# First loads in a new order, and 19 more tile transposes moved from TensorE to DMA, in a hybrid decoder layer

## The diff under test

At the start x of the first group goes ahead of the constants, x of the second group follows on the same queue, and the other loads are released by earlier ones or by norm steps; half the steps that split the bias rows run on ScalarE; the norms of groups 5 to 8 and of FFN sets 2 to 5 are turned by DMA transposes, with the gain multiplied in place afterwards; w_pg comes in two halves. The model's issue cost of a GpSimd DMA is 0.6 instead of 0.9, and one buffer is aligned to 32 bytes. The table MOVES has other numbers all over and thus another order of instructions everywhere; its text is left out.

```diff
@@ -747,7 +747,7 @@
             run = min(list(out.ap)[-1][1], list(in_.ap)[-1][1]) * 4
             if "transpose" in kw:
                 nb = run = 2048
-            o = P.add(eng, (out, in_, kw), [in_], [out], 0.9 if eng == "pool" else 0.06, dma=True, nbytes=nb,
+            o = P.add(eng, (out, in_, kw), [in_], [out], 0.6 if eng == "pool" else 0.06, dma=True, nbytes=nb,
                       after=after)
             o.rate = nb / 1.2 if "transpose" in kw else 330e3 if run >= 4096 and _dsize(out.dtype) == 2 else 350e3 if run >= 8192 else 335e3 if run >= 4096 else 280e3 if run >= 2048 else 230e3 if run >= 512 else 160e3 if run >= 256 else 60e3 if run >= 128 else 10e3
             return o
@@ -859,6 +859,7 @@
         BSR = A.bf(2 * 512, ("p (y t) -> p y t", dict(y=2)))
         BL = A.bf(512)
         SELB = A.bf(16)
+        A.off = (A.off + 31) // 32 * 32
         AT[3] = A.bf(8 * 256, k8(8))
         AT[0] = A.bf(8 * 256, k8(8))
         UT[3] = A.bf(4 * 256, h4)
@@ -949,10 +950,13 @@
             sl, t = grp[0]["slot"], grp[0]
             o_ = H_OFF // 4 + sl * DM
             if one:
+                r = []
                 for j in range(2):
-                    q = dma(AR[:, o_ + DM * j:o_ + DM * (j + 1)], xp[t["i"] // 2][:, DM * j:DM * (j + 1)], eng)
-                    q.rate = min(q.rate, 250e3 if eng == "sp" else 1e9)
-                return
+                    r.append(dma(AR[:, o_ + DM * j:o_ + DM * (j + 1)], xp[t["i"] // 2][:, DM * j:DM * (j + 1)], eng,
+                                 after=af))
+                if grp is GROUPS[0]:
+                    r[0].rate = 650e3
+                return r
             dma(AR[:, o_:o_ + DM * len(grp)], xs if t["ty"] else xp[t["i"] // 2], eng, after=af)
 
         rp = AR[0:9, NUM[0].offset:NUM[0].offset + 1024].rearrange("p (a n) -> p a n", a=2)
@@ -960,11 +964,11 @@
         def thirds(p, out, mcol):
             q = QTD[0].rearrange("p j t -> p (j t)")
             c1, r1, c2 = q[0:9, 0:512], QCSS.rearrange("p h e -> p (h e)")[0:9, 0:512], q[0:9, 512:1024]
-            cp("dve", c1, p)
+            cp("act", c1, p)
             tt("dve", r1, p, c1, ALU.subtract)
-            cp("dve", c2, r1)
+            cp("act", c2, r1)
             tt("dve", r1, r1, c2, ALU.subtract)
-            ts("dve", r1, r1, CPK[0:9, mcol + 2:mcol + 3], ALU.mult)
+            act(r1, r1, AF.Copy, scale=CPK[0:9, mcol + 2:mcol + 3])
             stt("dve", r1, c2, CPK[0:9, mcol + 1:mcol + 2], r1, ALU.mult, ALU.add)
             stt("dve", out, c1, CPK[0:9, mcol:mcol + 1], r1, ALU.mult, ALU.add)
 
@@ -973,18 +977,11 @@
 
         P.tag = "start"
         memset("dve", ONEB[:], 1.0)
+        x0 = load_x(GROUPS[0], one=True)
         dma(CPK[:, 0:192], cpk[:, 0:192])
-        load_x(GROUPS[0], one=True)
-        dma(WU2[0].rearrange("p k n -> p (k n)"), w_u2[0], eng="pool")
-        load_x(GROUPS[1], eng="pool", one=True)
-        dma(WU2[1].rearrange("p k n -> p (k n)"), w_u2[1], eng="pool")
-        load_x(GROUPS[2], eng="pool", one=True)
-        load_x(GROUPS[3], eng="pool")
-        dma(CPK[:, 192:512], cpk[:, 192:512], eng="pool")
-        ws_load(0, BIG[0], "pool")
-        dma(rp, rpk[:, 0:2, :], eng="pool")
-        dma(GROW, gln[0].partition_broadcast(128), eng="pool")
-        load_win("v")
+        load_x(GROUPS[1], one=True)
+        for hp in range(2):
+            dma(WU2[hp].rearrange("p k n -> p (k n)"), w_u2[hp], eng="pool", after=x0[:1])
         act(SMALL[:, 0, 0:1], ONEB[:, 0:1], AF.Square)
         P.warm = cp("dve", IDB[:], IDF).idx
         memset("dve", BSR, 0.0)
@@ -1005,9 +1002,6 @@
             memset("dve", v_[:, :, 128:129], 1.0)
         ts("dve", GN[:, G_MLG:G_MLG + 4], GN[:, G_MLG:G_MLG + 4], 0.5, ALU.mult)
         ts("dve", GBI[32:64, 1:2], GBI[32:64, 1:2], -1.0, ALU.mult)
-        wgc = CPK[:, 448:512].rearrange("p (k c) -> p k c", k=8)
-        for c_ in (0, 4):
-            cp("dve", WGT[:, :, 8 * c_:8 * c_ + 4], wgc[:, :, c_:c_ + 4])
         oh = GSM[0][:, 0:4]
         tt("dve", oh, IDF[:, 0:4], IDF[:, 32:36], ALU.add)
         tt("dve", oh, oh, IDF[:, 64:68], ALU.add)
@@ -1037,6 +1031,8 @@
             o_ = act(abf, hsrc, AF.Copy, scale=rs) if eng == "act" else ts("dve", abf, hsrc, rs, ALU.mult)
             if xbar:
                 dma(dst, abf, transpose=True)
+                if goff is not None:
+                    tt("dve", dst, dst, GN[:, goff:goff + 8].unsqueeze(2).to_broadcast([128, 8, 128]), ALU.mult)
                 return o_
             p = psb("N")
             trs([(p[:, kc * 128:(kc + 1) * 128], abf[:, kc * 128:(kc + 1) * 128], IDB[:]) for kc in range(8)])
@@ -1066,7 +1062,7 @@
             nops = []
             for j, t in enumerate(GROUPS[gi]):
                 nops.append(norm_T(t["n"], 0, Hs(t), AB[t["n"] % 2], AT[gi % NAT][:, :, j * 128:(j + 1) * 128], G_MIX,
-                                   eng="dve" if gi < 4 else "act"))
+                                   eng="dve" if gi < 4 else "act", xbar=gi > 4))
             return nops
 
         def stage_U(gi):
@@ -1427,13 +1423,27 @@
             P.tag = f"N{gi}"
             nops[gi] = stage_N(gi)
             if gi == 0:
+                P.tag = "start"
+                load_x(GROUPS[2], nops[0][1:], "pool", one=True)
+                P.tag = "V0"
+                late = [P.ops[-3]]
+                load_win("v", after=late)
+                dma(CPK[:, 192:512], cpk[:, 192:512], eng="pool", after=late)
+                ws_load(0, BIG[0], "pool", late)
+                dma(rp, rpk[:, 0:2, :], eng="pool", after=late)
+                dma(GROW, gln[0].partition_broadcast(128), eng="pool", after=late)
+                P.tag = "G0"
+                wgc = CPK[:, 448:512].rearrange("p (k c) -> p k c", k=8)
+                for c_ in (0, 4):
+                    cp("dve", WGT[:, :, 8 * c_:8 * c_ + 4], wgc[:, :, c_:c_ + 4])
                 P.tag = "V0"
                 thirds(rp[:, 0, :], BL[0:9, :], 58)
                 mix_consts(0, BIG[0], BIG[1][:, 0, :])
                 bias_rows(0, rp[:, 1, :])
-                load_win("m", after=nops[0][:1])
             if gi == 1:
-                load_win("oqk", after=nops[1][:1])
+                load_x(GROUPS[3], nops[1][:1], "pool")
+                load_win("m", after=nops[1][:1])
+                load_win("oqk", after=nops[1][1:])
                 load_wout(nops[1])
             P.tag = f"U{gi}"
             stage_U(gi)
@@ -1472,7 +1482,7 @@
         def norm_B(k):
             P.tag = f"BN{k}"
             for j, t in enumerate(TG[k]):
-                norm_T(t["n"], 44, Hs(t), AB[t["n"] % 2], A2T[k][:, :, j * 128:(j + 1) * 128], G_FFN)
+                norm_T(t["n"], 44, Hs(t), AB[t["n"] % 2], A2T[k][:, :, j * 128:(j + 1) * 128], G_FFN, xbar=k > 1)
 
         norm_B(0)
         norm_B(1)
@@ -1499,7 +1509,8 @@
             if qd + 2 < 4:
                 load_q(qd + 2)
             if qd == 2:
-                dma(WG, w_pg, eng="pool")
+                for hf in range(2):
+                    dma(WG[:, hf * 4:hf * 4 + 4, :], w_pg[:, hf * 4:hf * 4 + 4, :], eng="pool").rate = 250e3
                 dma(WP, w_pp, eng="pool")
                 for kc in range(8):
                     ts("dve", WG[:, kc, :], WG[:, kc, :], GN[:, G_PLE + kc:G_PLE + kc + 1], ALU.mult)
```

More of the change, by code:

```diff
@@ L585 @@
 MOVES = """
[L586 to L614, removed]
+B0 -569  B1/pe 15.2  B1 55.2  B2/pe 70.2  B2 52.7  B3/pe 31.8  B3 36.9  C/pe 13.2  C/dve 106.1  G0 -74.9
@@ new lines @@
+G2/dve -13.1  G2 -22  G3 -13.4  G4/pe 11.5  G4/act 31.6  G4 -25.1  G5/dve 2.2  G6/dve 47.4  G6 -39.7  G8/dve -15.3
+G8 16.9  M0/act -52  M0 -48.5  M1/pe -7.4  M1/dve 19.4  M1 -14.6  M2/pe -3.2  M2 -14.5  M3/pe 19.2  M3/dve 4.9
+M3/pool 2  M4/pe -41.2  M4 41.4  M5 -83.3  M6/pe -5.1  M6 -1.3  M7/pe 10.5  M7/act 5.8  M7/dve 6.5  M7 18.5
+M8/pe -18.6  M8/act 36.3  M8 10.7  N1/dve 2.2  N1 30.7  N2 22.1  N4 -8.2  P0/act -7.4  P0 -83.9  P1/pe -2.9
+P1 -15.8  P2/pe 22.8  P2 -20.1  P3/pe 21.6  P3 -40.7  P4/pe 0.8  P4 4.6  P5 -10.5  P6/pe -3.3  P6 -7.2  P7/pe -7.8
@@ new lines @@
+P7/act -16.5  P7 37.8  P8 59  SU/pe -15.2  SU 187.8  U3/pe -27.2  U3 17.7  U8 -4.8  V1/pe -13.9  V1 28  V2/pe -15.5
+V2/dve -26.5  V2 15  V3/pe -33.1  V3 33.3  V4 -12.6  V5/pe -18.8  V5/act 21  V5 -31.6  V6 56  V7/pe -33.8  V7 -13.5
+V8 175  #52 -2.7  #54 -4.2  #55 -0.4  #72 11.6  #101 -9.3  #119 -8.9  #120 -4  #144 22.6  #153 -5.2  #158 -11.1
+#179 -21.3  #184 -6.5  #190 -20.8  #226 15.9  #235 -6.5  #237 -14.5  #261 -12.6  #275 -34.8  #294 -1.1  #295 -0.2
+#310 4.8  #312 8.4  #316 1.8  #324 18  #332 14  #337 -10.2  #340 -3.2  #343 -6.5  #357 -11.6  #358 -19.4  #389 7.2
@@ new lines @@
+#415 14.6  #416 4.4  #426 -2.8  #427 -12  #432 -7.5  #443 9.1  #479 20.9  #494 -7.3  #501 1.5  #504 -4.4  #506 -7.7
+#537 -13.7  #563 -5.2  #582 -2.8  #585 -8.3  #586 5.1  #591 14.5  #592 -25.8  #593 16.4  #602 -8.9  #635 45.4
+#636 14.5  #661 4.8  #669 25.7  #675 12.9  #681 10.4  #696 -26.3  #732 32.4  #747 -8.5  #755 5.6  #756 4.6
```

(15 more changed lines are left out.)

## The program it belongs to

```
def _layer(h, pe, state, ...):
    a = rmsnorm(h, norm_mix)
    z = a @ w_in                        # 1024 -> 3080
    u, vg, q, k, vm, o, zi, zf = split(z)
    u = gelu(u);  vg = layernorm(gelu(vg), gm_ln_g, gm_ln_b)
    y_gm = u * (tril(w_s) @ vg + b_s)   # chunks of 128 tokens, 4 heads
    hm, state = mlstm(q, k, vm, zi + b_i, log_sigmoid(zf + b_f), state)
    y_ml = sigmoid(o) * rmsnorm(hm)
    h = h + concat([y_gm, y_ml]) @ w_out
    h = h + square(relu(rmsnorm(h, norm_ffn) @ w_up)) @ w_down    # 1024 -> 4096 -> 1024
    h = h + sigmoid(rmsnorm(h, norm_ple) @ w_ple_gate) * (pe @ w_ple_proj)
    return h, state, vg
y = rmsnorm(h, norm_final)
```

## Where the time went without the edit

| | before |
|---|---|
| time, median of 3 | 894.06 us (893.78 to 896.02) |
| profiled execution, time | 895.13 us |
| its span, slowest core | 893.6 us (cores 885.9 to 893.6) |
| granted TensorE clock of the cores | 0.992 to 0.997 |
| PE busy | 871.0 us (97%) |
| VectorE, ScalarE, GpSimd busy | 540.9, 395.2, 206.7 us |
| chain that ended last | PE 91%, DMA 4% (load of w_pg 3%, x 1%) |
| DMA transposes | 32, 3.1 us from issue to landing (median) |
| DMA share of the stretches 300 to 350, 350 to 375, 375 to 400 us | 0.86, 0.75, 0.18 |

### Its profile

The page is one execution under the profiler, slowest core; times in us unless marked ns, Lnnn a source line. Parts: engine busy times, 40 slices in busy tenths (PEclk is TensorE's granted clock), DMA queues, the critical chain, the costliest instruction groups (busy, mean ns, idle before and its releaser), DMA issues.

```text
span 893.6 us, 17044 instructions; the slowest of 8 cores (885.9 to 893.6 us)
## 1 busy us (share of the span) xinstructions
PE 871.0 (97%) x5846; PEld 524.6 (59%) x5846; DVE 540.9 (61%) x1089; ACT 395.2 (44%) x769; POOL 206.7 (23%) x313
## 2 busy tenths in 40 slices
PE   5999999999999999999999999999999989999995
PEld 2677776777776755555555556555555535454552
DVE  4789776587776885555445555354554436565565
ACT  2577564866577655341111112211121226455454
POOL 5245322525333442110001101000001002232121
PEclk9999999999999999999999999999999999999998
DMA  8995322016042489700174111760016512442322
GB/s 195 201 185 97 119 72 95 15 16 150 3 58 40 64 180 173 151 3 1 25 118 96 47 48 67 123 95 25 27 28 114 91 31 57 123 120 73 99 74 88
DMA packets 46742, 75.60 MB, mean 85 GB/s; under 512 B 23052, under 2 KB 25360, under 8 KB 45378
## 3 DMA queue, kind: packets, MB, share of 16 engines
q0 software_dynamic: 13920, 33.76, 24.3%
q1 hardware_dynamic: 32738, 40.77, 15.1%
HBM read 81.23 MB, written 18.12 MB: 111 GB/s over the span
## 4 chain that ended last, share of the span: by engine, by line
PE 91%; DMA 4%; DVE 1%; issue 1%; ACT 1%; POOL 1%; POOLq 0%; SPq 0%; ACTq 0%; DVEq 0%
PE pb L252 91%; DMA AR<-w_pg 3%; DMA AR<-xp 1%; DVE AR L252 1%; ACT AR L252 1%; POOL SMALL L252 1%; SPq L276 0%; POOLq L283 0%; ACTq L235 0%; DVEq L235 0%; POOLq L235 0%; DVE SMALL L252 0%
## 5 line engine op out<-in xcount | busy, mean ns | idle before, releaser
L252 PE MATMUL pb<-AR 128*128 128x256 bf16 (+5 forms) x5280 | 839.0, 319 | 3.6 <-DVE AR L252 3.4
L252 PEld LDWEIGHTS pb<-AR 128*128 128x128 bf16 (+1 forms) x5280 | 487.4, 98 | 330.5 <-issue 11.7
L252 ACT ACTIVATE AR<-pb 128x384 f32<-128x384 f32 (+5 forms) x356 | 172.1, 494 | 380.4 <-PE pb L252 318.3
L252 DVE TENSOR_TENSOR AR<-AR,pb 128x512 f32<-128x512 f32 (+3 forms) x226 | 132.6, 591 | 128.7 <-PE pb L252 127.7
L252 DVE TENSOR_TENSOR AR<-AR 128x384 bf16<-128x384 f32 (+7 forms) x257 | 129.6, 506 | 104.0 <-ACT AR L252 100.3
L252 ACT ACTIVATE AR<-AR 128x1024 bf16<-128x1024 f32 (+6 forms) x172 | 110.7, 676 | 76.8 <-DVE AR L252 49.2
L252 POOL TENSOR_SCALAR SMALL<-SMALL 128x1 f32<-128x1 f32 x84 | 29.4, 350 | 273.6 <-ACT AR L252 241.6
L252 POOL TENSOR_TENSOR SMALL<-SMALL,NEGH 128x1 f32<-128x1 f32 (+1 forms) x102 | 70.0, 688 | 35.6 <-DVE SMALL L252 23.7
L252 ACT ACTIVATE AR<-AR,SMALL 128x1024 bf16<-128x1024 f32 (+1 forms) x61 | 62.8, 1045 | 25.9 <-POOL SMALL L252 19.2
L252 DVE TENSOR_TENSOR AR<-pb,CPK 128x1024 bf16<-128x1024 bf16 (+2 forms) x52 | 52.7, 1025 | 15.4 <-PE pb L252 15.3
L252 DVE TENSOR_TENSOR AR<-pb,AR 128x258 f32<-128x258 f32 (+3 forms) x86 | 47.9, 579 | 19.8 <-PE pb L252 17.9
(11 more groups left out here) (71 smaller groups left out, 210.0 us busy)
## 6 DMA issues: line engine op xcount, KB each, us to landing
AR<-w_up POOLq DMA_DIRECT2D x8, 1024.0 KB, 11.3
AR<-w_down POOLq DMA_DIRECT2D x8, 1024.0 KB, 10.8
y_p<-AR SPq DMA_DIRECT2D x15, 512.0 KB, 3.0
hscr<-AR SPq DMA_DIRECT2D x8, 512.0 KB, 2.9
AR<-xp SPq DMA_DIRECT2D x4, 1024.0 KB, 6.0
AR<-hscr SPq DMA_DIRECT2D x8, 512.0 KB, 7.4
AR<-sC SPq DMA_DIRECT2D x8, 512.0 KB, 4.3
o_Cs<-AR SPq DMA_DIRECT2D x8, 512.0 KB, 2.8
```

What stands on the lines that cost most here:

```text
L252: ins = getattr(e, name)(**kw)
```

## Measured

About level: a run takes 0.35% less time than it did.

The changed kernel took 891.62 us (median of 6 runs), against 895.58 us for the kernel before in the same session; their ratio is 0.9965 (95% interval 0.995 to 0.998). Beside the 894.06 us known at the time of the prediction it is some 2.4 to 3 us faster.

What follows compares the result with a forecast made beforehand. PE was taken to set the time, busy 871.0 of 893.6 us. 894.1 - 8.4 (transposes) - 3 (start) - 1.5 (gate weights) = 881 us, plus 1 for new waits: 882 us, range 875 to 892.

Steps and rivals of the forecast that it cites:

- 19 x 0.44 = 8.4 us of PE work taken out: Eight mixer norms and eleven FFN norms no longer turned on PE, each group of eight transposes holding it 0.44 us.
- DMA transposes land after 3.1 us, mostly with idle DMA, so few new waits: Turns on SyncE's DMA land after 3.1 us; FFN norms run one or two groups of some 20 us ahead of use.
- The way to the other side: First FFN norms: queued DMA transposes hold both row buffers, costing 12 us, ending near 897 us; slower by over 0.3%: 0.07.
- a term of 1 us: Allowance of 1 us added to the forecast time for small new waits from the new order.
- The start: 3 us, bounds 0 to 6: Kernel start: x0 in front brings the first real transposes from 16.69 to about 11 us, gaining 3 us.
- The gate weights: 1.5 us: VectorE's wait for w_pg until 704.53 us: two halves start the scaling earlier, gaining 1.5 us, bounds 0 to 3.

## Looking back

### Why the direction held and the size did not

**The main cause.** The forecast was 882 us (875 to 892 us, and 86% for faster by over 0.3%). The direction held; 891.6 us lies at the upper edge of the range, and the gain was a quarter of the 12 us forecast. PE's saved work was there; most of it was eaten in the first quarter of the FFN. Eleven norm tiles are turned there by DMA while h and the next weights are loading, and the transposes are slow. With only two buffers of normalised rows the next tile's norm can't start until a slow transpose has read its buffer, so the transposes follow one another (9.0, 9.5 and 9.8 us from issue to landing in the chain of waits), the last tile of an FFN set comes late, and PE stands 5.8 us for it. Useful work and transposes apart, the slowest core lost 9.5 us from 340 to 440 us, to this stop and the lowered clock behind it, where the kernel before lost 1.6. With four buffers for eight of the tiles, and every instruction, load and transpose in its place, the kernel took 885.6 us (ratio to the kernel before 0.9919, 0.9895 to 0.9943, against 0.9965 for the change): 4.1 us by the ratios, whose intervals lie apart, and 6.0 us by the medians, gained from buffers alone. The late tile's transpose was then issued 5.4 us earlier and PE stood 2.5 us for it. With those turns put back on TensorE in the same order it took 888.4 us (0.9945).

**"19 x 0.44 = 8.4 us of PE work taken out": right.** The transposes' part of PE's work fell from 22.6 to 14.5 us, by 8.1. It shows where no DMA transpose held PE: from 100 to 340 us the changed kernel's slowest core did 222.7 us of useful work against 221.0, its fastest 224.8 against 221.2, with 3.4 us of transposes saved there on the slowest core.

**"DMA transposes land after 3.1 us, mostly with idle DMA, so few new waits": this step failed.** The 3.1 us were the median of the transposes before, nearly all of them in a stage with a light DMA load. In the FFN's first quarter single ones took up to 11.2 us on the slowest core, ScalarE and VectorE stood 17.2 and 20.0 us for them, and PE 5.8 us for the multiply behind one. "Mostly with idle DMA" was against the shares of 0.86 and 0.75 known before. The load on the DMA engines is the cause: with the second quarter's weights released later, the four transposes in the gap before the first of those loads landed in 3.0 to 3.1 us and the four issued behind it in 8.0 to 19.0 us, and the kernel took 897.2 us, because the stall came in later FFN sets. The Trainium skill, page "Trainium Kernel Development and Optimization", section "Key Constraints", says that DMAs issued from SP, ACT and POOL run on the same 16 DMA engines and interleave; these landings agree.

**The way to the other side was the right one, and priced at 7% on top of a term of 1 us.** I wrote that transposes would hold the two buffers of normalised rows, the norms would run one behind the other and PE would wait some 1.5 us for each of eight. The mechanism is what the rows show. It cost 7.9 us in fact, 6.0 us as PE idle between 340 and 400 us and much of the rest as clock: the granted clock was 0.94 and 0.89 in the two stretches of 20 us around the stop. The DMA shares of 0.86 and 0.75 in those stretches were on the table; the expected value of this term should have been several us, not one. My guess after the result, that the harm was VectorE standing at the gain multiply with PE's evictions behind it, was wrong: with the multiplies moved up to 6 us later in VectorE's order the kernel took 895.1 us, and PE stood 5.0 and 5.4 us for the moved multiplies themselves.

**"The start: 3 us, bounds 0 to 6": mis-sized.** The first transposes came at 10.89 us as forecast (11), and at 40 us PE was 5.5 us ahead in useful work. But x of later groups now comes later, and PE had less ready work beside the chain of the gates: between 40 and 60 us it stood 2.6 us and ran fillers, with a granted clock of 0.91 there and 0.94 in the next 20 us. At 100 us both kernels had done 67.0 us of useful work (69.3 and 68.9 on the fastest cores). The term is zero there; by 340 us, with fillers counted as lost, the changed kernel had lost 2.5 us more. The load of x of the fourth group landed at about 43 us, where it had landed by 27 us. That later x is the reason was not shown: the run with the old loads (927.7 us) got an order that left PE waiting 9.2 us for GpSimd and can't tell.

**"The gate weights: 1.5 us": the term was too small, its cause wrong.** From 700 us to the end the slowest core lost 12.2 us instead of 17.6, 5.4 us less. But with w_pg in one load again the kernel took 891.2 us, with no wait of PE between 700 and 750 us. The stop was gone with the new order, in which the scaling comes at another place and the next small load no longer runs beside this one; which of the two was not tried apart. So the 5.4 us are luck as far as the prediction goes: they hid as much of the loss. And it was a matter of the slowest core alone: the fastest core before had hardly a stop there (12.5 us lost, 12.0 after).

**The sum.** On the slowest cores of the two profiles: transposes 8.1 us gained (8.4 forecast), up to 340 us 2.5 lost (3 gained forecast, for the start), FFN's first quarter 7.9 lost (1 forecast), end 5.4 gained (1.5 forecast), from 440 to 700 us 0.2 gained; together 3.3 us where 12 were forecast.

### What to carry to other kernels

A DMA transpose takes no TensorE work, but it lands later the more the DMA engines carry beside it (3.1 us or 8 to 19 us here); price it in the stretch where it runs, on the slowest core, and give its source enough buffers that the next norm need not wait for its read. When a stall shows two engines waiting at the same DMA, look first at what released TensorE itself: here it was the data, the turned tile, and not an eviction. And when a program makes its own instruction order, keep the order fixed in an experiment: the same edit was 896.0 us with a new order and 888.4 us with the old one.

### What the runs showed of the hardware that was not expected

- A DMA transpose of 128x1024 bf16, SBUF to SBUF, landed in 3.0 to 3.1 us with no load of h or weights beside it and in 8.0 to 19.0 us beside the loads of the second quarter's weights (1 MB each), in one and the same run.
- Stops of PE of some 5 us cost more than their length here: after the 5.77 us stop at 375 us the granted clock was 0.89 over the next 20 us, and 0.74 between 400 and 420 us in the run with the later weights, where 5.8 us of the 20 were idle.
- The cores differed more with the FFN turns on DMA: spans of 880.0 to 890.3 us for the changed kernel, 884.0 to 888.1 us with those turns on TensorE and the order kept, 885.9 to 893.6 us for the kernel before.
